# Folding the pooled groups' maps and scales into an output projection, in an eight-core encoder kernel

**Trace summary.** How to read it: one execution, slowest core, us unless ns; L and a number is a source line. 1 busy time by engine, 2 the same in 40 slices (tenths; PEclk the granted TensorE clock), 3 DMA queues, 4 the chain that set the end, 5 groups by cost and what they waited for, 6 DMA issues and landing times.

```text
span 2671.4 us, 38134 instructions; the slowest of 8 cores (2657.3 to 2671.4 us)
## 1 busy us (share of the span) xinstructions
PE 2592.1 (97%) x13058; PEld 1235.6 (46%) x13058; DVE 1576.4 (59%) x2362; ACT 701.6 (26%) x1211; POOL 336.0 (13%) x549
## 2 busy tenths in 40 slices
PE   6999998999999999999999999999999999999998
PEld 3584643444444444444444444444444444444443
DVE  5422796753568554784637836488265855479722
ACT  4521213222232321322223222222223222131221
POOL 3101003101011010100101010101102001010100
PEclk9999999999999999999999999999999999999999
DMA  9797996996479764853647545465556646463342
GB/s 215 148 206 158 218 234 169 195 221 198 170 191 219 220 215 164 231 189 134 218 156 218 195 137 214 156 218 180 178 187 186 217 146 202 159 204 140 136 178 106
DMA packets 151724, 496.04 MB, mean 186 GB/s; under 512 B 85200, under 2 KB 85712, under 8 KB 108400
## 3 DMA queue, kind: packets, MB, share of 16 engines
q1 hardware_dynamic: 136704, 406.64, 45.1%
q0 software_dynamic: 14832, 86.96, 18.1%
HBM read 482.98 MB, written 63.96 MB: 205 GB/s over the span
## 4 chain that ended last, share of the span: by engine, by line
PE 91%; DMA 5%; DVE 1%; issue 1%; ACT 1%; POOL 1%; SPq 0%; DVEq 0%; POOLq 0%; ACTq 0%
PE ps L450 55%; PE ps L598 20%; PE ps L458 12%; DMA kept<-sb_wr 3%; DMA sb_wr<-w_units 2%; PE ps L618 2%; PE ps L442 1%; DMA sb_h<-x 0%; DVE sb_h L1097 0%; POOL sb_rsd L1373 0%; DVE sb_hnt L1040 0%; PE ps L518 0%; PE ps L497 0%; PE ps L481 0%; ACT sb_hnt L779 0%
## 5 line engine op out<-in xcount | busy, mean ns | idle before, releaser
L450 PE MATMUL ps<-sb_hA,sb_wr 128*128 128x512 bf16 (+1 forms) x4160 | 834.5, 362 | 2.3 <-DMA sb_hA<-sb_hnt 1.5
L450 PE MATMUL ps<-sb_hB,sb_wr 128*128 128x512 bf16 (+1 forms) x3200 | 693.7, 379 | 12.1 <-DMA sb_wr<-w_units 8.3
L1148 DVE SCALAR_TENSOR_TENSOR sb_acc<-sb_hc,sb_cw,sb_acc 128x512 f32<-128x512 bf16 x960 | 669.7, 748 | 0.0
L450 PEld LDWEIGHTS ps<-sb_hA,sb_wr 128*128 128x128 bf16 x4160 | 406.3, 98 | 421.8 <-issue 4.8
L598 PE MATMUL ps<-sb_wr,sb_actT 128*128 128x512 bf16 (+1 forms) x2634 | 582.0, 380 | 4.2 <-DVE sb_h L1097 3.4
L450 PEld LDWEIGHTS ps<-sb_hB,sb_wr 128*128 128x128 bf16 x3200 | 312.0, 98 | 386.2 <-issue 20.7
L1097 DVE TENSOR_TENSOR sb_h<-ps,sb_h 128x512 f32<-128x512 f32 (+1 forms) x260 | 166.7, 684 | 493.6 <-PE ps L598 382.1
L1111 DVE TENSOR_TENSOR sb_actT<-ps,sb_Fall 128x512 bf16<-128x512 f32 (+2 forms) x376 | 245.8, 654 | 347.2 <-PE ps L450 333.3
L866 ACT ACTIVATE sb_Fall<-ps 128x512 f32<-128x512 f32 (+2 forms) x376 | 214.1, 571 | 891.4 <-PE ps L450 669.5
L598 PEld LDWEIGHTS ps<-sb_wr,sb_actT 128*128 128x128 bf16 (+1 forms) x2634 | 255.3, 98 | 322.3 <-issue 24.8
L779 ACT ACTIVATE sb_hnt<-sb_h 128x1024 bf16<-128x1024 f32 x161 | 168.9, 1051 | 343.8 <-DVE sb_h L1097 336.1
(11 more groups left out here) (114 smaller groups left out, 1137.3 us busy)
## 6 DMA issues: line engine op xcount, KB each, us to landing
sb_wr<-kept SPq DMA_DIRECT2D x240, 1024.0 KB, 6.5
sb_wr<-w_units POOLq DMA_DIRECT2D x53, 1024.0 KB, 15.8
sb_wr<-kept SPq DMA_DIRECT2D x52, 896.0 KB, 5.4
kept<-sb_wr SPq DMA_DIRECT2D x36, 1024.0 KB, 15.2
sb_g<-grow SPq DMA_DIRECT2D x38, 512.0 KB, 9.7
sb_h<-x SPq DMA_DIRECT2D x33, 512.0 KB, 11.5
out<-sb_h POOLq DMA_DIRECT2D x28, 512.0 KB, 3.8
sb_wr<-w_units POOLq DMA_DIRECT2D x10, 896.0 KB, 11.3
```

What stands on the lines that cost most here:

```text
L450: i = e.matmul(p[:, 0:n], view[:, k, oc * 128:(oc + 1) * 128], src[:, k, seg[0]:seg[1]], start=k == 0, stop=k == KC - 1)
L1148: e.scalar_tensor_tensor(out=acc[:, c, :], in0=src, scalar=col, in1=acc[:, c, :], op0=ALU.mult, op1=ALU.add).then_inc(*S.tap.up((t, c, j)))
```

**Starting point.**

| | before |
|---|---|
| median of 3 runs (lowest to highest) | 2672.44 us (2671.03 to 2672.99) |
| the profiled execution's time | 2672.98 us |
| its span, slowest core (all cores) | 2671.4 us (2657.3 to 2671.4) |
| TensorE matmul busy | 2592.1 us, 97% of the span |
| VectorE, ScalarE, GpSimd busy | 1576.4, 701.6, 336.0 us |
| chain that ended last | TensorE 91%, DMA 5%, VectorE 1%, ScalarE 1% |
| HBM read, written | 482.98 MB, 63.96 MB |

**Task.**

```python
def mixer_b(x, w_pool, scale):
    # multi-scale trailing mean pooling minus identity, per-group linear map, per-channel scale
    ...
    pooled = jnp.stack(outs, axis=2).astype(x.dtype)               # (B, S, G, dg)
    y = jnp.einsum("bsgc,gcd->bsgd", pooled, w_pool).reshape(bsz, s, B_WIDTH)
    return y * scale

# in the even layer
ya = mixer_a(u, v, a_w_s[e], a_b_s[e], a_ln_g[e], a_ln_b[e])
yb = mixer_b(zb, b_w_pool[e], b_scale[e])
h = h + jnp.concatenate([ya, yb], axis=-1) @ even_w_out[e]
```

**Change tried.** The group maps leave the per-tile work. Once, at the start, VectorE multiplies the maps (now laid out with the output channel on the partitions, and loaded in float32 into a buffer that is free then) by the channel scales; TensorE multiplies them with the lower four of the eight 128-row chunks of the even output projection's weights, and ScalarE writes the products over those chunks in the ring. The kept copies of the two units are stored after that. `out_even` waits for the pooled blocks themselves and the folded weights.

```diff
+    wpool_f = pb[:].rearrange("p r w -> p (r w)")[:, 0:1024].bitcast(F32)
...
-        def pool_map(t):
-            mix = mix_of(t)
-            for sg in esegs(t):
-                for g in range(4):
-                    p = take(("pm", t, sg, g))
-                    w.wait_ge(S.pooled, (t, NB - 1))
-                    i = e.matmul(p[:, 0:sg[1] - sg[0]], wpool[:, g, :], mix[:, 4 + g, sg[0]:sg[1]], start=True, stop=True)
-                    i.then_inc(*S.ps.up(("pm", t, sg, g)))
+        def fold(half, pos, view):
+
+            w.wait_ge(S.wpool, 0)
+            w.wait_ge(*loaded(pos))
+            for g in range(4):
+                p = take(("fold", half, g))
+                e.matmul(p[:], wpool[:, g, :], view[:, 4 + g, :], start=True,
+                         stop=True).then_inc(*S.ps.up(("fold", half, g)))
...
                 w.wait_ge(S.gated, (t, b))
-                w.wait_ge(S.mapped, (t, esegs(t)[-1], 3))
+                w.wait_ge(S.pooled, (t, b))
+                w.wait_ge(S.folded, (1, 3))
...
         two = [use(), use()]
-        pool_map(0)
         pooling()
-        pool_map(1)
+        for half, (pos, (view,)) in enumerate(two):
+            fold(half, pos, view)
...
                     if part == 0:
                         pooling()
-                        pool_map(i + 2)
...
-        def pool_map(t):
-            w.wait_ge(S.c, "all")
-            for sg in esegs(t):
-                for g in range(4):
-                    group = ("pm", t, sg, g)
-                    w.wait_ge(S.ps, group)
-                    e.activation(out=mix_of(t)[:, 4 + g, sg[0]:sg[1]], in_=bank(group)[:, 0:sg[1] - sg[0]],
-                                 func=AF.Copy, scale=avec[:, 8 + g:9 + g]).then_inc(*S.mapped.up((t, sg, g)))
-                    empties(group, S.mapped, (t, sg, g))
+        def fold(half, view):
+            for g in range(4):
+                group = ("fold", half, g)
+                w.wait_ge(S.ps, group)
+                e.activation(out=view[:, 4 + g, :], in_=bank(group)[:], func=AF.Copy).then_inc(*S.folded.up((half, g)))
+                empties(group, S.folded, (half, g))
...
-        pool_map(0)
         pooling(*left)
-        pool_map(1)
+        for half in range(2):
+            fold(half, unit_views(3 + half)[0])
...
                 pooling(*zs(i + 2))
-                pool_map(i + 2)
...
+        for g in range(4):
+            i = e.tensor_scalar(out=wpool[:, g, :], in0=wpool_f[:, g * 128:(g + 1) * 128], scalar1=avec[:, 8 + g:9 + g],
+                                scalar2=None, op0=ALU.mult)
+        i.then_inc(*S.wpool.up(0))
...
-                e.dma_start(out=wpool[:].rearrange("p g d -> p (g d)"), in_=wpool_d.ap()).then_inc(*S.cc.up(0))
...
+                    if u[1] == "out0":
+                        w.wait_ge(S.folded, (int(u[3] > 0), 3))
                     e.dma_start(out=kept_d[u].ap(), in_=ring[s][:, 0:unit_size(u)]).then_inc(*S.keep[s].up(pos))
...
+        e.dma_start(out=wpool_f, in_=wpool_d.ap()).then_inc(*S.c.up(3))
```

More of the change, by code:

```diff
@@ L309, in build @@
     S.pooled = signal("pooled")
-    S.mapped = signal("pool_mapped")
+    S.folded = signal("map_folded")
+    S.wpool = signal("wpool_scaled")
     S.wsT = signal("wsT_made")
@@ L778, in square @@
                 w.wait_ge(*hnt_taken[s])
+            if (t, gi, b) == (0, 1, H):
+                w.wait_ge(S.wpool, 0)
             e.activation(out=hnt[s][0:np_, :], in_=hap, func=AF.Square, scale=1.0 / 32,
@@ L1790 @@
                                                 chunkvec(np.asarray(b_scale, f)[0])], axis=1))
-    wpool = np.ascontiguousarray(np.transpose(np.asarray(b_w_pool, f)[0], (1, 0, 2)).reshape(128, 512))
+    wpool = np.ascontiguousarray(np.transpose(np.asarray(b_w_pool, f)[0], (2, 0, 1)).reshape(128, 512))
     pgen, pprev = _pool_mats(False)
```

**Forecast.** The prediction took TensorE to bound the kernel where the change acts, busy 97% of the span. Its terms, -11 + 1.1 + 0.4, gave about -9.5 us and so 2663 us, with a range of 2655 to 2670 us.

**After the run.** Change in run time: -0.48%.

The change made the kernel faster: the ratio of after to before is 0.9952, with a 95% interval of 0.994 to 0.9965, over 20 executions of each (medians 2662.12 and 2674.28 us). On 2674 us that is 12.8 us, between 9.4 and 16.0. All ratios and core means here leave disturbed executions out, which the medians do not; the experiments are given by these two.

The account below looks back on a forecast made before the run.

Parts of the forecast that it names:

- main term: In six later tiles, TensorE's stop in the odd down projection goes: about 1.85 us per tile, or 11 us.
- two terms for the start: At the start, 1.1 us more up to the output projection, and 0.4 us for four VectorE scalings ahead of the gating.
- The price of the stop: In the odd down projection of each later tile, wait and map matmuls together cost about 1.85 us.
- idle of 0.8 us: In each later tile's odd down projection, TensorE waits 0.8 us while ScalarE copies the last pooled block.
- matmul piece of 1.02 us: After that wait in each later tile, four map matmuls hold the chain for 1.02 us.
- The start: From last full pooling to output projection, eight ScalarE evictions at 0.594 us take 4.8 us; stretch about 7 us, +1.1.
- The four scalings on VectorE: At the start, they stand ahead of the gating that the first tiles wait for: 0.4 us.
- The way to a slower time: At the start, fold weights not landed, or late kept stores delaying the first 550 us: about 2680 us; slower, chance 0.06.
- the gap in the DMA engines' work: Near the start, between about 104 and 130 us, the DMA engines can take the later kept copies.

**Why the prediction was right.**

The forecast was 2663 us, 9.5 us off the time before, and the time came to 2662.12 us, a ratio of 0.9952. That is a gain of 12.8 us, between 9.4 and 16.0, so the forecast stands at its low edge: its main term held, and its two terms for the start were too high. That the two times differ by less than 1 us is in part luck, since the time before was 2672.44 us in the three runs at hand for the forecast and 2674.28 us in twenty. The main cause is the one it named. In each of six later tiles, TensorE stopped in the middle of the odd down projection until ScalarE had copied the last pooled block, then ran four map matmuls. That stop took 1.84 us more than the 0.10 us that the hand-over takes now, and six of them make 11.0 us. With these maps put back into the changed kernel, and its new start kept, the time was 1.0001 times the time before (0.9991 to 1.0012), and the mean over the eight cores stayed at 2670.2 us. With them taken out of the old kernel, and its old start kept, it was 0.9964 times (0.9948 to 0.9979), and that mean fell to 2658.9 us.

**The price of the stop: right as a sum.** The forecast added an idle of 0.8 us and a matmul piece of 1.02 us to 1.85 us. The trace has 1.84 by the gap, and 1.85 by the distance between tiles (316.00 to 314.15 us). Both parts count: the wait alone, put back without matmuls, widened the gap by 1.09 us; four matmuls on constant data widened it by 1.20 us, of which 0.18 was a wait for a PSUM bank. In the whole stop the trace has them at 0.98 us (1.08 us from the pooling matmuls to the maps, less the 0.10 of a plain hand-over) and 0.86 us (from the maps to the down projection). So the forecast's wait was too short and its matmuls too dear by 0.16 us or so each, and the two cancelled. Its idle of 0.84 us is counted from the end of the pooling matmuls, whose last 0.15 us the next matmul overlaps where nothing stops it; its 1.02 us go to the end of the last map, whose last 0.16 us the down projection overlaps. Put back apart, the two cost more, since each brought a little of its own: the idle was 0.94 us where it had been 0.84, and the matmuls had the bank to wait for. The stop was worth its full length, as the tiles' distance shows: TensorE is the bound there, and its next matmuls were ready.

**TensorE's time per matmul.** Eleven 128x512 matmuls of the down projection, each with weights of its own, take 2.54 us, so they start 0.216 us apart, and four cost about 0.86 us and not four of their durations of 0.378 us. The Trainium skill, in "TensorE: Matmul & The Clock Gate", section "Back-to-back issue gap", gives about 216 ns for an isolated gap at the higher clock and 512 columns; this trace agrees, at a granted clock of 1.00, the 2.4 GHz level. For a sustained stream of weight load and matmul the same section gives about 131 ns; here the measurement differs, and it decides.

**The start: mis-sized.** The forecast counted +1.1 us for a start in which the fold's eight copies stand one behind another at 0.594 us each, 4.8 us. They took 4.02 us, one every 0.49 us, because a copy's tail overlaps the next copy. From the end of `z` to the output projection it came to 6.05 us in place of 5.86, so the term was +0.2 us. By the first FFN matmul it was +0.3 us, measured from the first `z` matmul on. The section "What ACT_TABLE_LOAD costs" of the Trainium skill's "ScalarE: Activation LUTs" says that back-to-back activations overlap by about 93 ns; the shortest copy of 0.592 us less 0.49 is 0.10 us, which agrees, while for the longest, 0.686 us, it is 0.20. The trace of the kernel before had this spacing already, so the term could have been priced there: two ScalarE copies of about 0.6 us each start 0.50 us apart.

```profile
79.58 0.60 ACT L830 ACTIVATE sb_zbt<-ps 128x512 bf16<-128x512 f32 x1 [0.97 <-PE ps L458]
80.08 0.59 ACT L836 ACTIVATE sb_mixO<-ps 128x512 bf16<-128x512 f32 x1
```

**The four scalings on VectorE: counted at 0.4 us, cost nothing.** No row stood behind the 0.4. They take 0.87 us in a stretch in which VectorE waits for a product of TensorE (`Bc`) that the first gating needs. That wait was 2.64 us before and is 1.86 us after, and the gating starts no later: it stands 4.37 us behind VectorE's last step ahead of the scalings, before (51.28 to 55.65) and after (52.36 to 56.73). VectorE's timeline of the kernel after:

```profile
52.70 0.87 DVE L1250 TENSOR_SCALAR sb_wpoolb<-sb_pb,sb_avec 128x128 bf16<-128x128 f32 x4
55.43 1.13 DVE L1255 SCALAR_TENSOR_TENSOR sb_Bc<-ps,sb_avec,sb_Fall 128x128 f32<-128x128 f32 x4 [1.86 <-PE ps L483]
```

**The way to a slower time did not come about.** It was that the fold finds its weights not yet landed, or that the stores of the folded weights' copies, which now come later, hold up the ring of weight buffers. The fold ran directly behind the pooling matmuls with no wait for a load. The two stores began 25 us later, at 86.66 us in place of 61.60, and the new start with the old later tiles took the old time. Nor did they need the gap in the DMA engines' work that the forecast had set aside for them: it put the gap at 104 to 130 us, but the strip before still has 8 tenths up to 110, and after the change the engines stand idle from 110 to 130.

**What stays open.** The sum with the measured terms is -11.04 + 0.3, or -10.8 us; the ratio of the slowest cores says -12.8, between -9.4 and -16.0. The two agree within the interval. The means over the eight cores lie closer to the sum: 2664.4 us in the profiled execution before and 2653.9 in the one after, 10.5 us apart. The rest is scatter among the cores, as far as the runs show. TensorE's waits for first weights run from 2.6 to 8.3 us on the eight cores of one execution before and from 2.4 to 7.4 us after; they were 4.8 to 11.1 us with the new start and the old later tiles, and 3.7 to 11.9 us with the old start and no later maps, so they follow no part of the change. A share of the start in the gain is bounded by the new start with the old later tiles: 2.4 us at most on the slowest core, and 0.9 us on the mean of the eight.

**What to carry to other kernels.**

A small linear step between two larger products can be worth folding into the next weights when it makes the bound engine stop for another engine's copy: count the wait together with the matmuls, here about 1.0 and 0.9 us, and read both from the timeline at the place itself, from start to start. The one-time work that replaced it was free where it fell into an engine's existing wait, as the four scalings did; look for such a wait before counting the work. The removed stop was worth its full length here because the down projection's matmuls behind it were ready; no run shows a case where they are not. Where several cores run, compare a term on all of them before calling a difference between the slowest two an effect.

**What the runs showed of the hardware.**

Two things were not expected. Copies on ScalarE with 512 columns, 0.59 to 0.69 us each, start every 0.49 us when their inputs are ready, so a chain of them is shorter than the sum of its durations (eight in 4.02 us against 5.1 us by their median of 0.639). And four matmuls that need no data of another engine still waited for one, 0.18 us per tile: the PSUM bank that the fourth of them took was the one that ScalarE was still emptying.
